# Prompt attention by pairs of heads, in row tiles and column groups, in a two-layer decoder step

## The chip, the cores and the metric

The kernel runs on one core of one Trainium2 chip. The time is device microseconds of one execution of the whole program.

## The reference, cut to what matters

One inference step of a decoder with two layers, for a prompt of 512 tokens and for 8 sequences that add one token each to a paged cache of 1024 (the sample group). Layer 0 mixes tokens with a sparse attention, which keeps the best 256 keys by an indexer's scores (128 for the prompt), and rotates a part of queries and keys. Layer 1 mixes with forgetting attention: the cumulated log of a gate is added to the logits. Both have 16 query heads of 64 numbers in 4 groups, and each group shares one head of keys and values. A gated MLP follows in each layer. For layer 1:

```python
q, k, v, fg = jnp.split(h @ w_in, B_SPLITS, axis=-1)
logf = jax.nn.log_sigmoid(fg.astype(f32) + b_f.astype(f32))
c = jnp.cumsum(logf, axis=1)
...
logits = jnp.einsum('bqkgd,bskd->bkgqs', qg, k) * (HEAD_DIM ** -0.5)
logits = logits + (cq_ - ck_)
p = jax.nn.softmax(jnp.where(causal, logits, -jnp.inf), axis=-1)
o = jnp.einsum('bkgqs,bskd->bqkgd', p, v)
```

A row's cq drops out of the softmax, so the kernel adds only -ck. In layer 0 the mask is made of the scores, and nothing is added. All is f32.

## The kernel before, in words

Each engine has its own program, written out by hand; semaphores order them, and each engine takes its instructions in their order. Per layer the phases are: the projection of keys and values (`pe_head`), in layer 0 the indexer's scores and the choice of keys, the prompt attention (`pe_attn`, `act_attn`, `dve_attn`, `pool_attn`), the sample group's attention, the output projection, the MLP. Between phases all engines wait for each other. Before them lies the load of vectors and the modulation (a product of the weights `w_ada`), which goes on in pieces beside others.

Matrix products with weights are made of f32r products (one pass): ACT splits off the high part of a weight panel (`split_high`, line 523), DVE or POOL the low part (`split_low`, line 529), and three products are summed. Other products are f32, in several passes.

The prompt attention goes over the 4 groups of heads, g, and in each over 16 units u: 4 tiles of 128 queries, qt, times 4 heads, hh. A unit looks at (qt + 1) x 128 keys, so its width is 128, 256, 384 or 512. Group 0 and group 3 are written out, groups 1 and 2 are passes of one loop. In unit u PE does: the logits of u (line 1351), the transpositions of the weights of u - 2 (line 1364), the values of u - 3 (line 1373) and, after the fourth head of a query tile, the transposition of its outputs (line 1384).

- *Logits.* The queries of a group lie in `qst` on 64 partitions, and 16 more hold a selector of heads, `hsel`; the keys lie in `kaug` with the cumulated gate below, scaled, or zeros in layer 0. So one product over 80 rows gives the logits of a head with the forget term.
- *Weights.* DVE adds the mask to the scaled logits and takes the row's bound in one operation (line 1546), ACT takes the exponential and the row's sum (line 1441), PE turns blocks of 128 x 128, ACT copies them (line 1449).
- *Values.* One product for each block of 128 keys: turned weights stand still, 64 columns of a head's values stream. DVE divides the four heads of a tile by their sums (lines 1515, 1517), PE turns the result in two blocks, ACT copies it (line 1455).
- *The next group's queries.* PE has their projection in 16 parts of six products (`pe_qpart`, line 1297), placed by a table from unit to part, `QPARTS`; ACT copies the sums out (`act_raw`, line 1414), layer 0 rotates them (PE line 1312, DVE lines 1498 to 1503), and ACT and DVE copy them to `qst` head by head (`to_qst`, lines 1423 and 1424). POOL copies the sample group's queries (line 1582) and makes the low parts of the weights.
- *In layer 0* DVE also carries the selection of the sample group's keys, 64 steps of one operation over 8 x 1025 numbers (`take`, lines 1527 and 1529), one to a unit.
- *The last group* has no queries to project; there PE turns cached keys of the sample group (`pe_keys`), with four products as filler before each piece (`pe_busy`, line 1324).

Ahead of a layer's head phase POOL fills constants (`pool_fixed`), loads `hsel` by a DMA (line 1051), waits for it, and in layer 1 then gathers the cached log gates, eight transfers (lines 446 and 449). In layer 1 `pe_cum`, `act_cum` and `dve_cum` make the cumulated gate of the prompt.

## Time and profile before

| | |
|---|---|
| Three runs | 1650.27, 1646.24 and 1649.08 us |
| Their median | 1649.08 us |
| Profiled execution | span of 1650.1 us, the time from its first to its last instruction |
| Instructions | 30739 |
| PE busy | 1545.7 us, 94% of the span |
| DVE busy | 746.4 us, 45% |
| ACT busy | 660.7 us, 40% |
| POOL busy | 193.5 us, 12% |

No own time beside its span is given for the profiled execution; the longest of the three runs is 0.2 us longer than that span. The prompt attention of layer 0 lies from 222.0 to 394.5 us of the span, that of layer 1 from 989.7 to 1144.1. Busy time of PE counts a matmul from its issue to its modelled end, so records that follow each other overlap, and the pace of PE is read from start to start.

### The profile page before, as it was taken

The numbers are of one execution on the slowest core, as the hardware profiler recorded it, in microseconds if no ns is written. First come the engines' busy times: TensorE is split into PE (matmuls) and PEld (weight loads), VectorE is DVE, ScalarE is ACT, GpSimd is POOL, SyncE is SP. The second block draws the span as 40 slices with busy tenths as digits, with TensorE's granted clock in tenths as the row PEclk, the third lists the DMA queues.
The fourth block names the chain that finished last, engine by engine and source line by source line (L and its number), as shares of the span: only waits on it lengthen the run. The fifth ranks groups of instructions, "written<-read, shape, count | busy, mean of one in ns | idle before, by whom it ended". The sixth has DMA issues, their size and how long they took to land.

```text
span 1650.1 us, 30739 instructions
## 1 busy us (share of the span) xinstructions
PE 1545.7 (94%) x12320; PEld 1400.0 (85%) x12320; DVE 746.4 (45%) x1515; ACT 660.7 (40%) x1217; POOL 193.5 (12%) x283
## 2 busy tenths in 40 slices
PE   6998778999799999999999979999799999999998
PEld 4884567886599999999999878887599999999998
DVE  1437967774345333333453622222336343444454
ACT  4424344454234334334433535554224333334233
POOL 0131521111010000000000331211010000000012
PEclk9799889999899999999999999999799999999999
DMA  9438630033623455454332130013621232322131
GB/s 290 131 108 272 203 111 26 1 128 125 208 77 122 135 178 166 139 180 134 111 122 71 34 140 26 27 73 130 239 95 60 95 100 78 102 76 90 44 103 52
DMA packets 154561, 189.92 MB, mean 115 GB/s; under 512 B 6805, under 2 KB 148413, under 8 KB 150166
## 3 DMA queue, kind: packets, MB, share of 16 engines
q1 hardware_dynamic: 144930, 147.90, 28.3%
q0 software_dynamic: 5600, 36.44, 5.9%
q10 hardware_dynamic: 3936, 4.24, 0.9%
q8 instruction: 67, 1.10, 0.3%
q14 instruction: 28, 0.23, 0.0%
HBM read 183.92 MB, written 4.83 MB: 114 GB/s over the span
## 4 chain that ended last, share of the span: by engine, by line
PE 79%; DVE 7%; issue 5%; ACT 3%; DMA 3%; POOL 2%; SPq 1%; ACTq 0%; DVEq 0%; POOLq 0%; PEldq 0%
PE ps L545 55%; PE ps L1297 4%; PE ps L1373 3%; PE ps L1351 3%; PE ps L571 2%; PE ps L1318 2%; PE ps L1364 1%; DMA ring<-in_w_ada 1%; PE ps L1603 1%; PE ps L1660 1%; PE ps L1324 1%; PE ps L582 1%; DVE wL L529 1%; DVE rt L688 1%; ACT wH L523 1%
## 5 line engine op out<-in xcount | busy, mean ns | idle before, releaser
L545 PE MATMUL ps<-hH,wH 128*128 128x260 f32 x2608 | 534.1, 286 | 18.8 <-DVEq L416 7.0
L545 PE MATMUL ps<-hH,wL 128*128 128x260 f32 x2608 | 528.3, 284 | 0.0
L545 PE MATMUL ps<-hL,wH 128*128 128x260 f32 x2608 | 527.6, 284 | 0.0
L529 DVE TENSOR_TENSOR wL<-ring,wH 128x1024 fp32r<-128x1024 f32 (+1 forms) x168 | 200.1, 1193 | 528.3 <-ACT wH L523 527.4
L545 PEld LDWEIGHTS ps<-hH,wH 128*128 128x128 f32 x2608 | 405.4, 190 | 28.4 <-issue 12.5
L523 ACT ACTIVATE wH<-ring 128x1024 fp32r<-128x1024 f32 (+1 forms) x182 | 187.8, 1033 | 551.9 <-PE ps L545 530.4
L545 PEld LDWEIGHTS ps<-hH,wL 128*128 128x128 f32 x2608 | 405.0, 190 | 0.0
L545 PEld LDWEIGHTS ps<-hL,wH 128*128 128x128 f32 x2608 | 404.6, 190 | 0.0
L1441 ACT ACTIVATE arena<-arena 128x128 f32<-128x128 f32 (+3 forms) x128 | 72.1, 563 | 131.9 <-DVE arena L1546 131.8
L1373 PE MATMUL ps<-arena 128*128 128x64 f32 (+1 forms) x640 | 90.1, 273 | 15.2 <-ACT arena L1449 8.9
L1373 PEld LDWEIGHTS ps<-arena 128*128 128x128 f32 x640 | 83.2, 195 | 22.3 <-ACT arena L1449 13.1
L1351 PE MATMUL ps<-arena 80*128 (+4 forms) x256 | 94.8, 454 | 5.3 <-DVE arena L1424 2.5
L1546 DVE CUSTOM_DVE_ANT_0 arena<-ps,const 128x128 f32<-128x128 f32 (+3 forms) x64 | 31.3, 489 | 91.4 <-issue 71.0
L1933 POOL COPY arena<-arena 128x10 f32 (+1 forms) x44 | 11.5, 262 | 515.9 <-ACT arena L1836 515.9
L1364 PEld LDWEIGHTS ps<-const,arena 128*128 128x128 f32 x320 | 41.8, 142 | 31.1 <-issue 22.8
L571 PE MATMUL ps<-ring,cT 128*32 128x256 f32 x768 | 54.8, 418 | 9.4 <-DMA ring<-in_w_ada 8.9
L1364 PE MATMUL ps<-const,arena 128*128 128x128 f32 x320 | 57.3, 276 | 0.8 <-ACT arena L1441 0.8
L1297 PE MATMUL ps<-hH,wH 128*128 128x260 f32 x224 | 53.1, 321 | 4.8 <-DVEq L416 3.1
L754 POOL TENSOR_TENSOR rt<-rt,sq 128x520 f32<-128x520 f32 x20 | 26.2, 1309 | 263.5 <-ACT sq L666 262.3
L1449 ACT ACTIVATE arena<-ps 128x128 f32<-128x128 f32 (+3 forms) x128 | 53.8, 420 | 6.8 <-PE ps L1364 6.6
L2014 DVE TENSOR_TENSOR hL<-arena,hH 128x1040 fp32r<-128x1040 f32 (+1 forms) x36 | 52.2, 1478 | 7.2 <-ACT hH L2008 7.2
L1297 PE MATMUL ps<-hH,wL 128*128 128x260 f32 x224 | 48.7, 302 | 0.0
(300 smaller groups left out, 1781.5 us busy)
## 6 DMA issues: line engine op xcount, KB each, us to landing
ring<-in_w_ada SPq DMA_DIRECT2D x48, 1024.0 KB, 8.8
ring<-in_w_up SPq DMA_DIRECT2D x44, 1024.0 KB, 5.1
ring<-in_w_down SPq DMA_DIRECT2D x16, 1024.0 KB, 5.3
ring<-in_w_in_a SPq DMA_DIRECT2D x8, 1024.0 KB, 7.1
ring<-in_w_down SPq DMA_DIRECT2D x8, 768.0 KB, 5.0
ring<-in_w_in_b SPq DMA_DIRECT2D x6, 1024.0 KB, 6.4
ring<-in_w_o_a SPq DMA_DIRECT2D x4, 1024.0 KB, 10.5
ring<-in_w_o_b SPq DMA_DIRECT2D x4, 1024.0 KB, 9.0
```

What stands on the lines that cost most here:

```text
L523: act.activation(wH[:, h, 0:nk, 0:cols], panel_view(s)[:, HK * h:HK * h + nk, 0:cols], ACT.Copy).then_inc(S("w_hi"), 1)
L529: eng.tensor_tensor(wL[:, h, 0:nk, 0:cols], panel_view(s)[:, HK * h:HK * h + nk, 0:cols], wH[:, h, 0:nk, 0:cols].bitcast(F32), ALU.subtrac ...
L545: ins = pe.matmul(ps[:, 2 * p + half, 0:HT], w[:, h, kc, t * P:t * P + P], mov[:, k0 + kc, half * HT:half * HT + HT], start=(first and kc ...
L571: ins = pe.matmul(ps[q:q + 32, bank, 0:PC], cT[:, kc, :], panel_view(s)[:, kc, :], start=(kc < 4), stop=(kc >= 4))
L1297: ins = pe.matmul(ps[:, 2 * QPAIR + half, 0:HT], w[:, h, kc, t * P:t * P + P], mov[:, HK * h + kc, half * HT:half * HT + HT], start=(h + k ...
L1318: ins = pe.transpose(ps[:, bank, n * P:n * P + P], turned_keys(pages, c)[:, n, :], ident)
L1351: pe.matmul(ps[:, u % 2, 0:w], qst[0:K, hh, qt * P:qt * P + P], kaug[0:K, ds(g, 1), 0:w].rearrange("p o t -> p (o t)"), start=True, stop=T ...
L1364: ins = pe.transpose(ps[:, 2 + v % 2, kb * P:kb * P + P], Pr[:, v % 2, kb * P:kb * P + P], ident)
L1373: ins = pe.matmul(ps[:, 4, hh * HD:hh * HD + HD], PT[:, v % 2, kb * P:kb * P + P], Vt[:, kb, ds(gv * HD, HD)], start=(kb == 0), stop=(kb = ...
L1441: act.activation(Pr[:, u % 2, 0:w], Sm[:, u % 2, 0:w], ACT.Exp, bias=nm[:, u:u + 1], scale=-1.0, accum_out=lsum[:, u:u + 1]).then_inc(S("a ...
L1449: act.activation(PT[:, v % 2, 0:w], ps[:, 2 + v % 2, 0:w], ACT.Copy).then_inc(S("at_pt"), 1)
L2014: dve.tensor_tensor(hL[:, k, :], gT[:, g, :], hH[:, k, :].bitcast(F32), ALU.subtract).then_inc(S("g_lo"), 1)
```

## The change

The unit becomes a step, and a step is a pair of heads: 8 steps to a group, 32 in a layer, all written out, s. In step s PE does the logits of s, the transpositions of step s - 1, and in odd steps the values of the query tile k = (s - 3) / 2.

- *Logits:* the pair's queries lie on partitions 0 to 63 and 64 to 127 of a new buffer `qbuf`, double for two groups, in which the projection (and the rotation) leaves them; `to_qst` goes. Keys are kept twice, on both halves (`kdup`). Two products over 64 rows each go to two row tiles and two banks. In layer 1 two one-pass products come first, `pickR` with `cumR`, where `cumR` holds the cumulated gate's high and low part on 64 partitions, and again on the other 64. `hsel`, its load and its wait go.
- *Values:* a block's 64 columns of values stand still, and the turned weights of two heads, 256 columns, stream; heads e and e + 2 go to column group e, and query tiles to two banks by turns. The result lies turned as it is needed. The reciprocals of the sums are spread over 64 columns by POOL (`spread`), turned by PE, copied by ACT in layer 0 and DVE in layer 1 (`spread_rows`), and DVE multiplies by them (`outputs`).
- *Others:* the projection's parts begin with step 0; in layer 0 a step has two `take`; the filler at the cached keys is two products of 512 columns, later one; `act_cum` is one operation in place of four, `dve_cum` has three more; the sample queries' copies wait for one another.

```diff
-        qst = qflat.rearrange("p (h t) -> p h t", h=GR)
+        qbuf = qflat.rearrange("p (b a t) -> p b a t", b=2, a=2)
-        kaug = kflat.rearrange("p (g t) -> p g t", g=NKV)
+        kdup = kflat.rearrange("p (g t) -> p g t", g=NKV)
...
-        PT = part(2 * SEQ).rearrange("p (b c) -> p b c", b=2)
-        On = part(2 * PC).rearrange("p (b c) -> p b c", b=2)
+        PT = part(GR * SEQ).rearrange("p (h c) -> p h c", h=GR)
+        rlb = part(2 * PC).rearrange("p (b c) -> p b c", b=2)
+        rlx = part(2 * PC).rearrange("p (b c) -> p b c", b=2)
...
             for kb in range(QT):
+                for q in range(4):
+                    ins = pe.matmul(ps[32 * q:32 * q + 32, 0, kb * P:SEQ], lf[:, kb:kb + 2, :].rearrange("p t h -> p (t h)"),
+                                    const[:, K_TRI + 384:K_TRI + 384 + SEQ - kb * P], start=(kb == 0), stop=(kb == QT - 1))
...
+            act.activation(cumR[:, :], ps[:, 0, :], ACT.Copy, scale=-1.0 / SCALE).then_inc(S("cum_hi"), 1)
...
+            dve.wait_ge(S("cum_hi"), 1)
+            dve.tensor_copy(pickR[:, :], const[:, K_SUM:K_SUM + NH])
+            for q in (32, 96):
+                ins = dve.scalar_tensor_tensor(out=cumR[q:q + 32, :], in0=ps[q:q + 32, 0, :], scalar=-1.0 / SCALE,
+                                               in1=cumR[q:q + 32, :].bitcast(F32), op0=ALU.mult, op1=ALU.subtract)
+            ins.then_inc(S("cum_lo"), 1)
...
-            pool.dma_start(qst[HD:HD + NH, :, 0:SEQ], I["hsel"]).then_inc(S("in_hsel"), 16)
-            pool.wait_ge(S("in_hsel"), 16 * (l + 1))
...
+                    for e in range(2):
+                        for lo in (0, HD):
+                            in_turn(pool, pool.tensor_copy(kdup[lo:lo + HD, 2 * t + e, 0:SEQ], src[HD * e:HD * e + HD, 0:SEQ]))
...
-        QPARTS = ({3: (0, 1), 4: (2, 3), 5: (4, 5), 6: (6, 7), 10: (8, 9), 11: (10, 11, 12), 12: (13, 14, 15)},
-                  {3: (0, 1), 4: (2, 3), 5: (4, 5), 6: (6,), 7: (7,), 9: (8, 9), 10: (10, 11), 11: (12, 13), 12: (14, 15)})
+        NST = 2 * QT
+        NSTEP = NKV * NST
+        QPARTS = ({0: (0, 1, 2), 1: (3, 4), 2: (5, 6, 7), 4: (8, 9, 10), 5: (11, 12), 6: (13, 14, 15)},
+                  {0: (0, 1, 2), 1: (3,), 2: (4, 5, 6), 3: (7,), 4: (8, 9, 10), 5: (11, 12), 6: (13, 14), 7: (15,)})
...
-            pe_busy(pe, 2 * QPAIR + m % 2, 4)
+            pe_busy(pe, 2 * QPAIR + m % 2, 2 if m < 8 else 1)
...
+            def logits(s):
+                g, qt, t = s // NST, s % NST // 2, s % 2
                 w = (qt + 1) * P
+                if s % NST < 2:
+                    q_ready(pe, l, n0 + g, t)
+                if s:
+                    pe.wait_ge(S("at_sm"), U0 + 2 * s)
+                if l == 1:
+                    for e in range(2):
+                        lo, h = HD * e, g * GR + 2 * t + e
+                        pe.matmul(ps[:, e, 0:w], pickR[lo:lo + HD, h:h + 1].to_broadcast([HD, P]), cumR[lo:lo + HD, 0:w], start=True, stop=False)
+                for e in range(2):
+                    lo = HD * e
+                    ins = pe.matmul(ps[:, e, 0:w], qbuf[lo:lo + HD, g % 2, t, qt * P:qt * P + P], kdup[lo:lo + HD, g, 0:w],
+                                    start=(l == 0), stop=True)
+                ins.then_inc(S("at_s"), 1)
+            def turns(s):
+                qt = s % NST // 2
+                for e in range(2):
+                    pe.wait_ge(S("at_p"), U0 + 2 * s + e + 1)
+                    if s:
+                        pe.wait_ge(S("at_pt"), U0 + 2 * (s - 1) + e + 1)
                     for kb in range(qt + 1):
+                        ins = pe.transpose(ps[:, 2 + e, kb * P:kb * P + P], Pr[:, e, kb * P:kb * P + P], ident)
                     ins.then_inc(S("at_tr"), 1)
+            def values(k):
+                g, qt, bank = k // QT, k % QT, 4 + k % 2
+                pe.wait_ge(S("at_pt"), U0 + 4 * k + 4)
+                if k >= 2:
+                    pe.wait_ge(S("at_on"), Q0 + k - 1)
+                for kb in range(qt + 1):
+                    for e in range(2):
+                        ins = pe.matmul(ps[HD * e:HD * e + HD, bank, 0:2 * P], Vt[:, kb, g * HD:g * HD + HD],
+                                        PT[:, e:GR:2, kb * P:kb * P + P], start=(kb == 0), stop=(kb == qt))
+                ins.then_inc(S("at_o"), 1)
+                pe.wait_ge(S("at_rx"), Q0 + k + 1)
+                for t in range(2):
+                    ins = pe.transpose(ps[:, bank, 2 * P + t * P:2 * P + t * P + P], rlx[:, k % 2, t * P:t * P + P], ident)
+                ins.then_inc(S("at_otr"), 1)
             for t in range(2):
                 if l == 0:
+                    pe_qrot(pe, 0, n0, t, sq)
                 else:
                     for part in range(8):
                         pe_qpart(pe, "q1", 0, n0, 8 * t + part)
+            if l == 1:
+                pe.wait_ge(S("cum_lo"), 1)
+                pe.wait_ge(S("lf_past"), 2)
+            for s in range(NSTEP + 2):
+                g, x = s // NST, s % NST
+                if s < NSTEP:
+                    logits(s)
+                if 1 <= s <= NSTEP:
+                    turns(s - 1)
+                if s % 2 == 1 and s >= 3:
+                    values((s - 3) // 2)
+                if g + 1 < NKV:
+                    for part in QPARTS[l].get(x, ()):
+                        pe_qpart(pe, f"q{l}", g + 1, n0 + g + 1, part)
+                    if l == 0 and x in (3, 7):
+                        pe_qrot(pe, g + 1, n0 + g + 1, x // 4)
+                elif s < NSTEP:
+                    if x == 0:
+                        pe.wait_ge(S("at_pair"), n0 * 2 + 2 * NKV + 1)
+                    for m in (2 * x, 2 * x + 1):
+                        pe_keys(pe, l, m)
...
+        def spread_rows(eng, copy, l, k):
+            eng.wait_ge(S("at_otr"), l * NSTEP // 2 + k + 1)
+            copy(rlb[:, k % 2, :], ps[:, 4 + k % 2, 2 * P:4 * P]).then_inc(S("at_rb"), 1)
...
+            split_high(act, f"q{l}", 1, 0, 0)
+            for s in range(NSTEP + 3):
+                g, x = s // NST, s % NST
+                if l == 0 and g + 1 < NKV and x in (3, 7):
+                    act_raw(act, l, g + 1, x // 4)
+                if l == 1 and g + 1 < NKV and x == 4:
+                    act_raw(act, l, g + 1, 0)
+                if l == 1 and 1 <= g < NKV and x == 0:
+                    act_raw(act, l, g, 1)
+                if s < NSTEP:
+                    weights(s)
+                if l == 0 and s % 2 == 0 and s >= 4:
+                    spread_rows(act, lambda out, x: act.activation(out, x, ACT.Copy), l, (s - 4) // 2)
+                if 1 <= s <= NSTEP:
+                    turned_weights(s - 1)
+                if x == 0 and g + 1 < NKV:
+                    split_high(act, f"q{l}", g + 1, 0, 1)
+                if x == 6 and g + 2 < NKV:
+                    split_high(act, f"q{l}", g + 2, 0, 0)
+                if g == NKV - 1 and x < NST:
+                    for m in (2 * x, 2 * x + 1):
+                        act_keys(act, l, m)
...
+            def sums(k):
+                dve.wait_ge(S("at_p"), U0 + 4 * k + 4)
+                c = k % QT * GR
                 dve.reciprocal(rl[:, c:c + GR], lsum[:, c:c + GR]).then_inc(S("at_rl"), 1)
+            def outputs(k):
+                g, c = k // QT, k % QT * P
+                dve.wait_ge(S("at_rb"), Q0 + k + 1)
+                dve.tensor_tensor(OT[:, 2 * g:2 * g + 2, c:c + P], ps[:, 4 + k % 2, 0:2 * P].rearrange("p (t c) -> p t c", t=2),
+                                  rlb[:, k % 2, :].rearrange("p (t c) -> p t c", t=2), ALU.mult).then_inc(S("at_on"), 1)
...
+            for s in range(NSTEP + 3):
+                g, x = s // NST, s % NST
+                if s < NSTEP:
+                    logits(s)
+                if s % 2 == 0 and 2 <= s <= NSTEP:
+                    sums((s - 2) // 2)
+                if l == 0 and s < NSTEP:
+                    take(2 * s)
+                    take(2 * s + 1)
+                if s % 2 == 0 and s >= 4:
+                    if l == 1:
+                        spread_rows(dve, dve.tensor_copy, l, (s - 4) // 2)
+                    outputs((s - 4) // 2)
+                if l == 0 and x in (3, 7) and g + 1 < NKV:
+                    rope(g + 1, x // 4)
...
+            def spread(k):
+                n, c = k + l * NKV * QT, k % QT * GR
+                pool.wait_ge(S("at_rl"), n + 1)
+                if k >= 2:
+                    pool.wait_ge(S("at_otr"), n - 1)
+                pool.tensor_copy(rlx[:, k % 2, :].rearrange("p (h d) -> p h d", h=GR), rl[:, c:c + GR].unsqueeze(2).to_broadcast([P, GR, HD]))                    .then_inc(S("at_rx"), 1)
+                pool.wait_ge(S("at_rx"), n + 1)
+            split_low(pool, f"q{l}", 1, 0, 0)
+            split_low(pool, f"q{l}", 1, 0, 1)
+            for j in range(3):
+                slot, _, full = fill(f"K{l}", 0, j)
+                pool.wait_ge(S(full_name(f"K{l}", slot)), full)
+            samples(0)
+            for g in range(2, NKV):
+                for qt in range(QT - 1):
+                    spread(QT * (g - 2) + qt)
+                split_low(pool, f"q{l}", g, 0, 0)
+                spread(QT * (g - 1) - 1)
+                samples(g - 1)
+                split_low(pool, f"q{l}", g, 0, 1)
```

How it moves instructions. On PE in layer 1, units 12 and 13 of a written-out group (512 keys), before (`ps` is PSUM, `arena` the SBUF):

```order
L1351 MATMUL ps<-arena 128x512 [waits at_sm]
L1364 MATMUL ps<-const,arena 128x128 [waits at_pt,at_p]
L1364 MATMUL ps<-const,arena 128x128 x2
L1373 MATMUL ps<-arena 128x64 [waits at_pt]
L1373 MATMUL ps<-arena 128x64 x2
L1351 MATMUL ps<-arena 128x512 [waits at_sm]
L1364 MATMUL ps<-const,arena 128x128 [waits at_pt,at_p]
L1364 MATMUL ps<-const,arena 128x128 x3
L1373 MATMUL ps<-arena 128x64 [waits at_pt]
L1373 MATMUL ps<-arena 128x64 x2
```

and step 7 of a group after, in which the second pair of that query tile is computed:

```order
L1363 MATMUL ps<-cumR,pickR 128x512 [waits at_sm]
L1363 MATMUL ps<-cumR,pickR 128x512
L1366 MATMUL ps<-arena 128x512 x2
L1378 MATMUL ps<-const,arena 128x128 [waits at_pt,at_p]
L1378 MATMUL ps<-const,arena 128x128 x3
L1378 MATMUL ps<-const,arena 128x128 [waits at_pt,at_p]
L1378 MATMUL ps<-const,arena 128x128 x3
L1389 MATMUL ps<-arena 64x256 [waits at_on,at_pt]
L1389 MATMUL ps<-arena 64x256 x5
L1394 MATMUL ps<-const,arena 128x128 [waits at_rx]
L1394 MATMUL ps<-const,arena 128x128
```

Before, one head's logits, turns and values took turns, each with its wait; now four products follow one wait, then come the turns of two heads, then the values of a whole query tile (eight products in all) and, behind a wait for POOL's copy, the reciprocals' turns.

On DVE in layer 0, two units of 384 keys before (ISA is the reduction, MEMSET carries waits):

```order
L1546 ISA arena<-ps,arena 128x384
L1546 ISA arena 128x1
L424 MEMSET scrap 1x1 [waits tk_step]
L1529 MATCH_REPLACE arena<-small,arena 8x1025
L424 MEMSET scrap 1x1 [waits at_sm,at_p,at_s]
L1546 ISA arena<-ps,arena 128x384
L1546 ISA arena 128x1
L424 MEMSET scrap 1x1 [waits tk_step]
L1527 MAX small<-arena 8x8
```

and a step of 384 keys after:

```order
L425 MEMSET scrap 1x1 [waits at_sm,at_p,at_s]
L1523 ISA arena<-ps,arena 128x384
L1523 ISA arena 128x1
L425 MEMSET scrap 1x1 [waits at_sm,at_p]
L1523 ISA arena<-ps,arena 128x384
L1523 ISA arena 128x1
L425 MEMSET scrap 1x1 [waits tk_step]
L1544 MAX small<-arena 8x8
L425 MEMSET scrap 1x1 [waits tk_step]
L1546 MATCH_REPLACE arena<-small,arena 8x1025
```

Reduction and selection took turns; now two reductions follow each other, the second waiting for the first, and then come two steps of the selection.

On POOL, the start of layer 1's attention before:

```order
L1582 COPY arena<-arena 64x4 [waits at_q]
L1582 COPY arena<-arena 64x4 x7
L529 TENSOR_TENSOR wL<-ring,wH 128x1024 [waits w_hi,at_qall]
L529 TENSOR_TENSOR wL<-ring,wH 128x1024 [waits w_hi]
L1582 COPY arena<-arena 64x4 [waits at_q]
L1582 COPY arena<-arena 64x4 x7
L529 TENSOR_TENSOR wL<-ring,wH 128x1024 [waits w_hi,at_qall]
```

and after:

```order
L530 TENSOR_TENSOR wL<-ring,wH 128x1024 [waits w_hi] x2
L1585 COPY arena<-arena 64x4 [waits at_raw,past_full2,past_full1,past_full0]
L1585 COPY arena<-arena 64x4 [waits pool_step] x7
L1598 COPY arena<-arena 128x256 [waits at_rl,at_qall]
L1598 COPY arena<-arena 128x256 [waits at_rl,at_rx]
L1598 COPY arena<-arena 128x256 [waits at_otr,at_rl,at_rx]
L530 TENSOR_TENSOR wL<-ring,wH 128x1024 [waits w_hi,at_rx]
L1598 COPY arena<-arena 128x256 [waits at_otr,at_rl]
L1585 COPY arena<-arena 64x4 [waits at_raw,at_rx]
L1585 COPY arena<-arena 64x4 [waits pool_step] x7
```

The split of the second group's weights stood behind the first copies of sample queries and now stands ahead of them; the copies now wait for gathers too, and the spreads stand between, once ahead of a split and once behind it.

## Rows read from the trace of the kernel before

**Rows 1.** Spans of the cores: span, mean granted clock.

```profile
core 0: 1650.1 us, clock 0.960
```

**Rows 2.** Windows by group of heads: length, busy PE, PEld, DVE, ACT, POOL; clock.

```profile
263.30:307.30 44.00, 39.02 (x268) 33.58 (x266) 33.15 (x105) 21.18 (x59) 5.81 (x12) 0.96 0.09 25
...
351.60:394.50 42.90, 41.40 (x318) 36.80 (x317) 31.72 (x103) 26.40 (x73) 5.46 (x11) 1.00 0.32 123
...
1027.00:1064.80 37.80, 36.61 (x258) 32.03 (x257) 11.05 (x58) 20.84 (x59) 5.75 (x11) 0.95 0.09 29
```

**Rows 3.** Timeline of layer 1, PE: start, us, line, op, shape, count.

```profile
1016.26 1.02 PE L1351 MATMUL ps<-arena 80*128 80x512 f32 x2
1017.12 0.49 PE L1364 MATMUL ps<-const,arena 128*128 128x128 f32 x3
1017.45 0.78 PE L1373 MATMUL ps<-arena 128*128 128x64 f32 x6
1018.06 0.39 PE L1384 MATMUL ps<-const,arena 128*128 128x128 f32 x2
1018.21 0.48 PE L1297 MATMUL ps<-hH,wH 128*128 128x260 f32 x2
...
1019.72 1.02 PE L1351 MATMUL ps<-arena 80*128 80x512 f32 x2
```

**Rows 4.** Timeline of the score stage, PE, row tiles and column groups.

```profile
154.20 1.13 PE L1112 MATMUL ps<-arena 64*128 64x512 f32 x4
155.26 1.08 PE L1101 MATMUL ps<-arena 64*64 64x512 f32 x4
156.26 1.07 PE L571 MATMUL ps<-ring,cT 128*32 128x256 f32 x16
157.27 0.61 PE L582 MATMUL ps<-const,sq 128*128 128x9 f32 x4
```

**Rows 5.** Timeline of layer 1's sample stage, PE.

```profile
1147.91 3.81 PE L1603 MATMUL ps<-ring,arena 128*32 128x512 f32 x32
1151.66 0.55 PE L1318 MATMUL ps<-const,kmore 128*128 128x128 f32 x3
```

**Rows 6.** Lines of layer 0's attention, DVE: count, busy us, mean ns, idle.

```profile
L1527 DVE MAX8 small<-arena 8x8 f32<-8x1025 f32 x32 | 38.8, 1212 | 0.1
...
L1529 DVE MATCH_REPLACE8 arena<-small,arena 8x1025 f32<-8x1025 f32 x31 | 37.2, 1200 | 0.0
...
L1546 DVE CUSTOM_DVE_ANT_0 arena<-ps,arena 128x128 f32<-128x128 f32 (+3 forms) x63 | 30.3, 481 | 34.3 <-issue 34.1
...
L1517 DVE TENSOR_TENSOR arena<-ps,arena 128x256 f32<-128x256 f32 x14 | 6.0, 426 | 0.5
...
L1500 DVE TENSOR_TENSOR sq<-ps,const 128x520 f32<-128x520 f32 x6 | 4.1, 690 | 2.0 <-PE ps L1312 2.0
```

**Rows 7.** Timeline of layer 1's first group, POOL and PE.

```profile
992.55 4.67 POOL L529 TENSOR_TENSOR wL<-ring,wH 128x1024 fp32r<-128x1024 f32 x2 [1.80 <-ACT wH L523]
...
997.79 0.77 PE L1351 MATMUL ps<-arena 80*128 80x256 f32 x2
```

**Rows 8.** Chain that ended last, ahead of layer 1's attention: start, us, what.

```profile
940.54 5.14 DMA arena<-in_hsel
...
955.66 2.52 DMA ring<-in_cache_logf_b,idx
...
963.83 0.65 PE ps L945 x4
```

**Rows 9.** Timeline of the gate product's sums, PE.

```profile
954.78 0.21 PE L839 MATMUL ps<-const,arena 128*8 128x16 f32 x2
```

**Rows 10.** Windows of 4 us in layer 0; clock is third from last.

```profile
266.00:270.00 4.00, 2.06 (x14) 1.46 (x13) 3.96 (x14) 3.78 (x11) 2.36 (x1) 1.00 0.00 0
270.00:274.00 4.00, 3.56 (x17) 3.27 (x18) 1.55 (x7) 0.74 (x4) 2.37 (x1) 0.64 0.00 0
...
286.00:290.00 4.00, 2.31 (x18) 1.89 (x17) 3.76 (x12) 2.14 (x7) 0.00 (x0) 1.00 0.00 0
```

More of the change, by code:

```diff
@@ L875, in act_cum @@
             act.wait_ge(S("gate_pe"), 4)
-            for g in range(NKV):
-                act.activation(kaug[HD:HD + NH, g, 0:SEQ], ps[HD:HD + NH, 0, :], ACT.Copy, scale=const[HD:HD + NH, K_HG + g:K_HG + g + 1])
+            act.activation(cumR[:, :], ps[:, 0, :], ACT.Copy, scale=-1.0 / SCALE).then_inc(S("cum_hi"), 1)
             act.wait_ge(S("gate_pe"), 3)
@@ L1376, in pe_units @@
-                if u == 0 and not first:
-                    logits(u)
-                v = u - 5
-                if (v >= 0 or not first) and v < NU and v % GR == GR - 1:
-                    qt = v % NU // GR
-                    pe.wait_ge(S("at_on"), n * QT + (v // GR + 1))
-                    pe.wait_ge(S("at_ot"), n * QT + (v // GR + 1))
-                    for t in range(2):
-                        ins = pe.transpose(ps[:, 5, t * P:t * P + P], On[:, qt % 2, t * P:t * P + P], ident)
-                    ins.then_inc(S("at_otr"), 1)
@@ L1522, in take, with logits @@
-            def take(n, step):
-                dve.wait_ge(S("tk_step"), n * NU + (step + 1))
+            def logits(s):
+                qt = s % NST // 2
+                w = (qt + 1) * P
+                mask = maskP[:, qt, 0:w] if l == 0 else const[:, K_CAU + SEQ - w:K_CAU + SEQ]
+                dve.wait_ge(S("at_s"), N0 + s + 1)
+                for e in range(2):
+                    u = s % NST * 2 + e
+                    if s:
+                        dve.wait_ge(S("at_p"), U0 + 2 * (s - 1) + e + 1)
+                    if s or e:
+                        dve.wait_ge(S("at_sm"), U0 + 2 * s + e)
+                    settle(dve)
+                    dve.tensor_tensor_reduce(Sm[:, e, 0:w], ps[:, e, 0:w], mask, -SCALE, 3e38, ALU.add, ALU.min, nm[:, u:u + 1])\
+                        .then_inc(S("at_sm"), 1)
@@ L1525, in take @@
+            def take(step):
+                dve.wait_ge(S("tk_step"), step + 1)
                 settle(dve, 1)
@@ new lines, in late @@
+            def late(x):
+                gather_rows(pool, late_keys(x).rearrange("p j c -> p (j c)"), K, 4 + x).then_inc(S(f"late_k{x}"), 16)
+            for k in range(QT * (NKV - 2), QT * NKV):
+                spread(k)
+                if k == QT * (NKV - 2) + 1:
+                    gather(pool, f"K{l}", 0, 3, K, 3)
+                if k == QT * (NKV - 1) - 1:
+                    slot, _, full = fill(f"K{l}", 0, 3)
+                    pool.wait_ge(S(full_name(f"K{l}", slot)), full)
+                    samples(NKV - 1)
+                    pool.wait_ge(S("w_used"), used(f"q{l}", 3, 0))
+                    late(0)
+                    late(1)
+                if k == QT * (NKV - 1):
+                    late(2)
+                    late(3)
```

247 lines of the change are left out of this document (58 added, 189 removed).

## The prediction

> **What bounds the kernel now.** Read first the span [rows 1] and then the time of each group of heads in the two prompt attentions [rows 2], because the change lies there. A middle group of layer 0 takes 44.0 us with PE busy for 39.0 and DVE for 33.2; one of layer 1 takes 37.8 with PE busy for 36.6 and DVE for 11.1. So layer 1 is PE's. In layer 0, DVE carries the sample group's selection beside the logits, and neither engine is idle for long.
>
> PE's work in a group is summed from the timeline of one unit of 512 columns in layer 1 [rows 3], start to start, at full clock. Logits: 0.86 us at 512 columns, so 0.86 x (1/4 + 2/4 + 3/4 + 1) x 4 heads = 8.6. Transpositions of weights: three in 0.33, so 40 in 4.4. Values: six records, two to a block of 128 keys, in 0.61, so 40 blocks in 8.1. Four turned outputs at 0.2: 0.8. Sixteen parts of the next query projection, two in 1.51: 12.0. Sum 33.9, and the group takes 37.8: 3.9 are waits and half clock.
>
> **The change, part by part.**
>
> *Logits in two row tiles.* The nearest rows are in the score stage of this kernel, where two products over 64 rows go to two row tiles: both, at 512 columns each, take 1.06 us until the next product starts [rows 4]. That is one stream of 0.86 and 0.20 of entry, not two streams. A pair so costs 0.86 x w/512 + 0.20, and two pairs at four widths 5.9 us. Layer 1 adds the forget term in one pass in place of four: a quarter of the streaming, 0.05 to 0.21, and 0.1 of entry, sum 1.9. Bounds: streams one after the other add 4.3 for the logits and 1.1 for the forget term; no entry takes off 2.4.
>
> *Values in two column groups.* Now 64 output columns stand still and two heads' 256 columns stream. Eight products of 256 columns in four column groups take 1.01 us, two rounds [rows 4]; sixteen of 512 columns in four groups take 3.75, or 0.94 a round [rows 5]. So a block costs 0.47 to 0.50; I take 0.5 and 10 blocks make 5.0 instead of 8.1. One after the other they would cost 0.86 a block, as much as now.
>
> *Sum on PE, layer 1:* 5.9 + 1.9 + 4.4 + 5.0 + 0.8 + 12.0 = 30.0, that is 3.9 less than 33.9. The copies into the place of the queries go, and the projection's parts start at step 0 of a group instead of unit 3, so of the 3.9 of waits I leave 1.5: 31.5 a group, 6.3 less than 37.8.
>
> Does the new order expose a wait? Between two logits PE has the turns, half a values group and one to three parts, at least 1.9 us; DVE's two reductions need 1.6 at 512 columns [rows 6] (0.48 is the mean over the widths), and the weights' copies on ACT run beside the next logits. Covered, if closely. What is late next is ACT's copy of the turned weights, a few tenths.
>
> *Layer 1.* In the first group the two splits on POOL take 4.67 us from 992.55, and the fifth head's logits come at 997.79 [rows 7]. The changed order asks for the first split before step 0's parts, so PE waits there with everything behind it: logits of step 1 stand after those parts. I find step 2 at the same time as now, and only the six steps behind it gain: 5. Two middle groups: 12.6. The last group: 3.9 of products and 1.9 of filler ahead of the key transpositions (4096 columns fewer, at 0.12 us per 260 [rows 3]), less an estimated 1.4 for a longer tail: 4.4. Layer 1: **22.0 less**.
>
> *Layer 0.* DVE's work in a group: 16 reductions at 0.48, 7.7; eight maxima and eight replacements at 1.21 and 1.20, 19.3; four outputs at 0.43, 1.7; two rotations of three products at 0.69, 4.1 [rows 6]. That is 32.8, in line with the 33.2 of [rows 2]; for read-outs, divisions and the wait of a pair's second reduction for its first I add an estimated 2.4: 35.2. PE would need 30.0, less 1.9 of forget term, and 1.8 for two rotations of 520 columns at the logits' rate: 29.9. So DVE bounds it. PE's largest stretch, the odd step after a wide group (turns, four blocks of values, parts), is about 4.5 against DVE's 3.2 there, but the logits of the next step go out early in DVE's step, so part is made up. I leave 3.8 of waits: 39.0, 5.0 less than 44.0. First group 3 (its start waits for the split too), two middle 10, the last (31.1 of DVE, waits, a tail of 6.5; 41.1 against 42.9 [rows 2]) 1.8. Layer 0: **14.8 less**.
>
> *No transfer of the head selector.* In layer 1 it holds POOL for 5.14 us ahead of eight gathers, whose last lands at 958.18, about 5.1 later for it, and the gate follows [rows 8]. But the same gate wants PE's sums of the gate product, which end at 954.99 [rows 9], some 3.2 before the last gather's landing now, and the transpositions that follow stand behind PE's projection and ACT's copies, so I estimate that they move by 1.6, from 963.83. **1.6 less**; bounds 0 and 3.2. In layer 0 POOL then waits for the modulation anyway: nothing.
>
> *Nothing:* the doubled key copies on POOL (ahead of a barrier for which POOL waits already), the low part of the sums on DVE (beside the first projection), the cumulated sums in four column groups (as [rows 5]). If that cover were gone, 1 to 2 us each. POOL also gets a copy for each values group; PE waits for it, and on POOL it stands behind a split of 2.3 [rows 7]. The sums are ready three steps ahead, so this hides; uncovered it is one split a group, 16 in all.
>
> *A rule against the change.* Between row tiles, the whole array and column groups PE changes six times in two steps. What the rows show of such a change is 0.20 for the pair of 1.06 [rows 4], and little at the column groups; the sum above has one for each logits pair and some of 0.1 a values group. The Trainium skill, TensorEngine Tiling (Array Packing), Key Properties, says that a change of tiling mode, not merely of tile, drains the engine. By it, at 0.20 each time, a pair of steps would cost 0.7 more, and the sum would be some 16 us smaller.
>
> *Sum:* 22.0 + 14.8 + 1.6 = 38.4 off the span of 1650.1 [rows 1], 1611.7. The median of the runs lies 1.0 under that span: **1611**.
>
> **Rivals.**
>
> *Emptying and chains.* Every change of tile shape costs 0.20, 0.7 in a pair of steps; all 16 pairs of layer 1 pay it, 11 us, and half of layer 0's, 5; with single logits banks a few more tenths of waits a step come on top. For it: the pair shows 0.20. Against it: the column groups show next to none. 38 less 18: 1630. The drain rule cited above leads here.
>
> *DVE and PE without waits.* Layer 0 at DVE's 35.2 and layer 1 at PE's 30.0: some 18 more, 1593. Against it: one bank for each head of the pair.
>
> *The pairs don't pair.* Streams one after the other: PE's work in layer 1 would be 33.9 + 1.9 and entries, the waits saved cancel that, 1649. [Rows 4, 5] speak against it.
>
> *Slower: PE's clock falls in layer 0.* PE would have 30 of 39 us to do with gaps of up to 2.5 beside the rotations. Each us of PE work at 1.2 GHz instead of 2.4 costs one more. From 266 to 270 PE is busy for 2.06 us of 4, and then the granted clock is 0.64; from 286 to 290 it is busy for 2.31, and the clock stays at 1.00 [rows 10]. So the trace holds both outcomes behind loads much alike. Layer 0 has 125 us of PE work and 28 of slack, and the whole gain is 38: slower than now once over 66 us of it run at 1.2 GHz. At three quarters: 1678.
>
> **How the numbers follow.** Forecast (1597 to 1625) 0.60; emptying and chains (1625 to 1640) 0.16; no waits (below 1597) 0.12; no pairing 0.05; slower by the clock 0.07. A change of under 0.3%, 5 us, can't be told from none. Faster 0.88, same 0.05, slower 0.07. The range takes the forecast's case with its unknown prices and most of the first rival, and leaves out the tails: 1596 to 1636.
>
> **What would show it.** Pairs of logits at 1.0 to 1.1 us at 512 columns and a block of values at 0.5, start to start; a middle group of layer 1 at 31 to 32 us and of layer 0 at 38 to 40, there with DVE busy nearly throughout; the first group's step 2 no earlier than now; the gate's gathers 5 us earlier, the attention of layer 1 some 1.6. Wrong would be a clock under 0.9 in middle groups, PE waiting for POOL's copy, or pairs of twice the stream.

## The result, and the profile after

Over four runs the changed kernel takes 1588.7 us (1587.44 to 1590.97), the kernel before 1648.46 beside it: ratio 0.9628, 95% interval 0.9608 to 0.9649, 59.8 us less. The forecast was 1611, the range 1596 to 1636: right in direction, too small, and the time lies below the range. The span, against [rows 1] (that execution took 1588.61 in all):

```profile
core 0: 1586.7 us, clock 0.971
```

Stretches of the two profiled executions, between the same instructions of PE, in us. They sum to 63.4, 3.6 more than the medians differ by. In each execution that has both numbers the span is 1.7 to 1.9 under the time; by that estimate the profiled one of before, with a span of 1650.1, took some 1652, 3.4 above its median.

| stretch | before | after | less | forecast |
|---|---|---|---|---|
| to layer 0's first rotation | 215.5 | 213.1 | 2.4 | 0 |
| from there to the end of its first group | 48.4 | 40.2 | 8.1 | 3 |
| layer 0, two middle groups | 88.3 | 71.0 | 17.3 | 10 |
| layer 0, last group | 42.4 | 39.8 | 2.6 | 1.8 |
| sample stages of layers 0 and 1 | 47.5, 44.2 | 43.9, 42.3 | 5.5 | 0 |
| layer 1, head up to the gate | 31.2 | 29.6 | 1.6 | 1.6 |
| layer 1, first projection and first group | 54.5 | 48.2 | 6.4 | 5 |
| layer 1, two middle groups | 75.4 | 61.2 | 14.2 | 12.6 |
| layer 1, last group | 41.7 | 36.9 | 4.8 | 4.4 |
| all else | | | 0.5 | 0 |
| sum | | | 63.4 | 38.4 |

The windows that answer to [rows 2], columns as there: both middle groups of layer 0, its last, a middle one of layer 1.

```profile
253.33:288.49 35.16, 32.17 (x226) 23.08 (x225) 32.52 (x103) 19.59 (x57) 7.85 (x14) 1.00 0.10 31
288.49:324.28 35.79, 32.24 (x226) 23.07 (x225) 32.80 (x103) 18.93 (x56) 6.44 (x14) 1.00 0.09 31
324.28:364.07 39.79, 34.54 (x235) 23.08 (x235) 33.34 (x104) 26.91 (x73) 7.32 (x17) 1.00 0.30 107
...
1015.71:1046.32 30.61, 30.61 (x233) 22.79 (x232) 11.67 (x60) 17.87 (x52) 6.45 (x14) 1.00 0.11 36
```

In layer 1 PE is busy without a gap. In layer 0 DVE is busy for 32.5 of 35.2, and the clock of the middle groups is full where it was 0.92 to 0.96. A second profile of the changed kernel has 35.17 for the first of these groups, and for the second 36.65 at a lower clock; the middle groups of layer 1 are 30.6 in both:

```profile
287.92:324.57 36.65, 33.65 (x225) 24.21 (x225) 33.10 (x103) 19.14 (x56) 6.42 (x14) 0.95 0.09 30
```

So a difference of under 1 us in a group of layer 0 is not told from none, and what part of layer 0's gain the fuller clock has is not separated.

PE's timeline in layer 1, as in [rows 3], the two steps of 512 columns:

```profile
1037.95 0.50 PE L1363 MATMUL ps<-cumR,pickR 64*128 64x512 f32 x2
1038.29 1.02 PE L1366 MATMUL ps<-arena 64*128 64x512 f32 x4
1039.24 0.88 PE L1378 MATMUL ps<-const,arena 128*128 128x128 f32 x6
1039.87 0.48 PE L1301 MATMUL ps<-hH,wH 128*128 128x260 f32 x2
1040.19 0.40 PE L1301 MATMUL ps<-hL,wH 128*128 128x260 f32 x2
...
1041.82 1.02 PE L1366 MATMUL ps<-arena 64*128 64x512 f32 x4
1042.77 1.09 PE L1378 MATMUL ps<-const,arena 128*128 128x128 f32 x8
1043.79 1.52 PE L1389 MATMUL ps<-arena 128*64 128x256 f32 x12
1045.24 0.44 PE L1394 MATMUL ps<-const,arena 128*128 128x128 f32 x2
```

Start to start: a pair's forget terms 0.34, its logits 0.95, three blocks of values 1.45, 0.48 each: within 0.11 of the forecast's prices. What it lacked stands where one kind of product follows another: six turns ahead of full-array products take 0.63, eight ahead of the values 1.02 instead of 0.84 (8 times 0.105); the values cost 0.14 beyond 0.435 a block, and a pair of logits 0.09 beyond 0.86. So a change between whole array, row tiles and column groups costs 0.09 to 0.18. The projection's first products take 0.32 instead of 0.24 behind turns that use the whole array as well, so that 0.08 is not a change of tiling. Read so at every width, a group is 5.2 of logits, 2.0 of forget terms, 4.9 of turns, 4.9 of values, 0.8 of reciprocals and 12.9 of projection: 30.7, and it takes 30.6.

### The profile page after: what moved, and what is told of

It is laid out like the page before. It is cut to its first block, busy times and chain, and to the rows that moved or that the text cites. A ratio compares the mean times of both kernels' runs of the same rounds, so it can differ in the third digit from the quotient of the medians.

```text
span 1586.7 us, 29749 instructions
## 1 busy us (share of the span) xinstructions
PE 1489.6 (94%) x12008; PEld 1314.0 (83%) x12008; DVE 750.5 (47%) x1518; ACT 646.6 (41%) x1182; POOL 213.4 (13%) x320
## 4 chain that ended last, share of the span: by engine, by line
PE 78%; DVE 10%; issue 5%; ACT 2%; DMA 2%; POOL 1%; ACTq 0%; SPq 0%; DVEq 0%; POOLq 0%; PEldq 0%
PE ps L546 58%; PE ps L1301 3%; DVE arena L1546 2%; PE ps L572 2%; DMA ring<-in_w_ada 1%; PE ps L1323 1%; PE ps L1389 1%; PE ps L1378 1%; DVE arena L1523 1%; PE ps L1698 1%; PE ps L1366 1%; PE ps L1641 1%; PE ps L583 1%; PE ps L652 1%; DVE wL L530 1%
## 5 line engine op out<-in xcount | busy, mean ns | idle before, releaser
L546 PE MATMUL ps<-hL,wH 128*128 128x260 f32 x2608 | 527.0, 284 | 0.0
L546 PEld LDWEIGHTS ps<-hH,wH 128*128 128x128 f32 x2608 | 404.3, 190 | 27.5 <-issue 12.5
L1378 PEld LDWEIGHTS ps<-const,arena 128*128 128x128 f32 x320 | 34.3, 141 | 32.3 <-issue 26.5
L1301 PEld LDWEIGHTS ps<-hH,wH 128*128 128x128 f32 x224 | 36.6, 202 | 19.2 <-issue 10.5
L1378 PE MATMUL ps<-const,arena 128*128 128x128 f32 x320 | 49.7, 284 | 2.8 <-ACT arena L1464 2.8
L1366 PE MATMUL ps<-arena 64*128 64x128 f32 (+3 forms) x256 | 50.1, 470 | 0.1
L1464 ACT ACTIVATE arena<-ps 128x128 f32<-128x128 f32 (+3 forms) x128 | 48.2, 429 | 3.7 <-PE ps L1389 3.0
L1301 PE MATMUL ps<-hL,wH 128*128 128x260 f32 x224 | 47.2, 294 | 0.0
```

Source lines behind the costliest of these rows:

```text
L546: ins = pe.matmul(ps[:, 2 * p + half, 0:HT], w[:, h, kc, t * P:t * P + P], mov[:, k0 + kc, half * HT:half * HT + HT], start=(first and kc ...
L1301: ins = pe.matmul(ps[:, 2 * QPAIR + half, 0:HT], w[:, h, kc, t * P:t * P + P], mov[:, HK * h + kc, half * HT:half * HT + HT], start=(h + k ...
L1366: ins = pe.matmul(ps[:, e, 0:w], qbuf[lo:lo + HD, g % 2, t, qt * P:qt * P + P], kdup[lo:lo + HD, g, 0:w], start=(l == 0), stop=True)
L1378: ins = pe.transpose(ps[:, 2 + e, kb * P:kb * P + P], Pr[:, e, kb * P:kb * P + P], ident)
L1464: act.activation(PT[:, 2 * (s % 2) + e, 0:w], ps[:, 2 + e, 0:w], ACT.Copy).then_inc(S("at_pt"), 1)
```

## The experiments

Each time is given as a ratio to the kernel before, run beside it on the same chip; the changed kernel's is 0.9628, and what lies over or under that is told in us of 1648. The intervals reach some 0.2% to 0.3% to either side, so small terms are read from stretches of the trace.

**What sets layer 0's pace.** First the selection is spread, one step behind each reduction:

```diff
                         .then_inc(S("at_sm"), 1)
+                    if l == 0:
+                        take(2 * s + e)
...
-                if l == 0 and s < NSTEP:
-                    take(2 * s)
-                    take(2 * s + 1)
```

> Layer 0 alone is edited: one step of the sample selection stands behind each of a pair's two reductions, where the changed kernel has both behind the second. DVE's work is the same. Theory A (layer 0 is DVE's work in a row; PE's long steps don't show, because two selection steps of 2.4 us run behind a pair's reductions while PE goes ahead): only 1.2 us are left behind the second reduction, PE's long odd steps come through, 1 us at two to four steps of a group, groups of 37 to 39 us in place of 35.2 to 35.8, 8 to 15 us slower. Rival B (layer 0 is paced by PE, whose work fell and whose clock is at full speed): no change, within 2 us. Layer 1 the same by both.

0.9637 (0.962 to 0.9654), 1.5 us slower: A's 8 to 15 is refuted, and the total alone would fit B. The middle groups take 36.5 and 36.9, the last 42.3, the first 1.5 less. In the first of the two middle groups DVE waits twice for PE's logits, 4.9 us in sum, where the changed kernel's has one wait of 1.0 (shown below):

```profile
262.77 0.42 DVE L1523 CUSTOM_DVE_ANT_0 arena<-ps,arena 128x256 f32<-128x256 f32 x1 [3.58 <-issue]
279.83 0.69 DVE L1523 CUSTOM_DVE_ANT_0 arena<-ps,arena 128x512 f32<-128x512 f32 x1 [1.30 <-issue]
```

Such waits are what A expects (in the first of them PE itself waits 1.14 for a split of POOL's), but the group is only 1.3 longer: much under A's size. Next the three lines with a minus above go, with the later wait for the last step, and nothing comes in, so the kernel leaves the selection out:

> The 64 steps of the sample group's selection in layer 0 are left out, so the sample group's mask is not that of the reference. Theory A: DVE's 19.3 us of a group go, and the group falls to PE's work, 29.9 by the sum and about 1 of entries: 30 to 32 us in place of 35.2 to 35.8, 12 to 20 us faster in all. Rival B (PE paces already): at most 2 us a group, under 8 in all. A third way, a chain of logits, reduction, exponential, transposition and copy that neither engine's work sets: groups stay over 33.5. Layer 1 is the same by all.

0.9541 (0.9522 to 0.9561), 14.4 us faster, as A says and B (under 8) does not. A middle group is PE's then:

```profile
250.77:282.51 31.74, 31.55 (x226) 23.01 (x225) 15.75 (x62) 19.64 (x57) 7.84 (x14) 1.00 0.11 34
```

Then the order again, with both steps of the selection (`take(2 * s)` and `take(2 * s + 1)`, where e is 0) between the reductions:

> Layer 0 alone: both selection steps of a pair stand between its two reductions, so nothing runs on DVE behind the second one while PE makes the next logits. DVE's work is the same. If the 2.4 us behind the reductions are what hides PE's long steps, as the run with one step on either side (1.2 us a group for 1.2 us less) and the two runs that take DVE work away suggest: DVE now waits for each pair of logits, 0.6 to 1.3 us a step with the signals, and PE's long odd steps come through: groups of 41 to 46 us in place of 35.2 to 35.8, 25 to 40 slower in all, back near the kernel before. If the order doesn't matter and only DVE's sum does: under 2 a group.

0.982 (0.9795 to 0.9844), 31.6 us slower; layer 0's groups take 42.9, 40.6, 42.1 and 50.6. In a middle group DVE's work is the same 32.2, and the waits are there. The window of that group, and from DVE's timeline three of its six entries with idle time ahead of them (in brackets, with the releaser):

```profile
260.67:301.31 40.64, 32.41 (x225) 23.03 (x225) 32.18 (x103) 19.40 (x57) 7.82 (x14) 1.00 0.09 27
```

```profile
266.40 0.42 DVE L1539 TENSOR_TENSOR arena<-ps,arena 128x256 f32<-128x256 f32 x1 [0.74 <-ACT arena L1482]
...
272.59 0.42 DVE L1523 CUSTOM_DVE_ANT_0 arena<-ps,arena 128x256 f32<-128x256 f32 x1 [2.88 <-issue]
...
292.13 0.69 DVE L1523 CUSTOM_DVE_ANT_0 arena<-ps,arena 128x512 f32<-128x512 f32 x1 [1.34 <-ACT arena L1455]
```

With three more of 0.84 to 1.06, they sum to 7.8. Four of the six, 3.6 us, are for ACT's copy of the reciprocals (line 1482). The 2.88 and the 1.34 end with PE's next logits, which begin at 271.83 and 290.95; the exponential that the second is put down to had ended at 291.54. So the selection behind the reductions hides both the logits and the reciprocals' way through POOL, PE and ACT. The changed kernel's middle group has one such entry:

```profile
263.98 0.42 DVE L1523 CUSTOM_DVE_ANT_0 arena<-ps,arena 128x256 f32<-128x256 f32 x1 [1.02 <-issue]
```

Last, two of a rotation's three products go to POOL; DVE keeps the one that reads PSUM:

```diff
+                if not first:
+                    dve.wait_ge(S("at_rot"), n * 2 + (t + 1))
+                    dve.wait_ge(S("at_rope"), n * 2 + t)
+                    dve.tensor_tensor(v520(sq[:, 1, :]), pair(QPAIR), v520(const[:, K_SIN:K_SIN + TOK]), ALU.mult).then_inc(S("at_pair"), 1)
+                    return
...
+                pool.tensor_tensor(sq[:, 0, :], x, const[:, K_COS:K_COS + TOK], ALU.mult).then_inc(S("at_rp"), 1)
+                pool.wait_ge(S("at_rp"), n * 2 + (t + 1))
+                pool.wait_ge(S("at_pair"), n * 2 + (t + 2))
+                pool.tensor_tensor(x, sq[:, 0, :], sq[:, 1, :], ALU.add).then_inc(S("at_rope"), 1)
```

> Two of the three products of each rotation in the groups of layer 0 go from DVE to POOL. If layer 0 is DVE's work in a row: DVE has 2.8 us a group less, the three groups with a rotation go from 35.2 to 35.9 down to 32.5 to 33.5, above the floor that the run without the selection showed (31.7); 6 to 9 us faster. Rival 1: layer 0 is not DVE's: under 2. Rival 2: POOL's products at about 1.3 us each come late or hold DVE's up: same or slower.

0.9593 (0.9566 to 0.9619), 5.8 us faster; groups of 33.9, 33.1, 33.1 and 38.0, 8.5 less in sum. Lines of layer 0, POOL's two products and DVE's:

```profile
L1606 POOL TENSOR_TENSOR arena<-sq 128x520 f32<-128x520 f32 x6 | 7.9, 1313 | 16.6 <-DVE sq L1502 16.6
L1603 POOL TENSOR_TENSOR sq<-arena,const 128x520 f32<-128x520 f32 x6 | 7.7, 1292 | 6.2 <-ACT arena L1435 6.2
```

```profile
L1502 DVE TENSOR_TENSOR sq<-ps,const 128x520 f32<-128x520 f32 x6 | 4.1, 677 | 0.0
```

DVE's product stays at 0.68, its selection at 1.21 and 1.20 [rows 6]. The Trainium skill, Perfetto Trace Analysis, Optimizing Scalar/DVE Operations, says that GpSimd and VectorE share a read port of SBUF, so that moving work between them might not help. In this run DVE's operations in the groups did not get longer, and the move helped. None of the long ones that stay takes both operands from SBUF. Where one does, the two engines do collide: the changed kernel has POOL's first split of layer 0's attention earlier, beside DVE's last product of the first rotation, and that product takes 2.29 in place of 0.70, the time before the change, where the two don't meet:

```profile
217.72 2.35 POOL L530 TENSOR_TENSOR wL<-ring,wH 128x1024 fp32r<-128x1024 f32 x1
218.35 2.29 DVE L1507 TENSOR_TENSOR arena<-arena,rt 128x520 f32<-128x520 f32 x1
```

```profile
220.34 0.70 DVE L1503 TENSOR_TENSOR arena<-arena,rt 128x520 f32<-128x520 f32 x1
```

In eleven of the twelve profiles with the new attention such a product meets the split; it takes 1.56 to 2.80 and ends about 0.56 behind the split's end each time. With the copies put back (below) they don't meet, and none of these products is longer than 0.70. PE waits for the same split then, so what this costs in all is not shown.

**Whether tiles run side by side.** The two loops of the values change places:

```diff
-                for kb in range(qt + 1):
-                    for e in range(2):
+                for e in range(2):
+                    for kb in range(qt + 1):
```

> The values of a query tile are issued column group after column group, where the changed kernel alternates the two groups block by block, so that streams of one column group follow each other. Work and layout are the same. If the alternation is what makes two products run side by side, a block costs 0.86 in place of 0.47, 10 blocks a group 3.9 more. Theory A: layer 1, which is PE's, 3.9 a group, 15 to 16 in all; layer 0 has about 4 us of PE to spare and shows at most 1 a group: 15 to 20 us slower. Rival B (both layers paced by PE): 3.9 in each of eight groups, 29 to 31 slower. If products of two column groups do not run side by side at all: no change.

0.9679 (0.9663 to 0.9696), 8.4 us slower: 1.4 a middle group of layer 1; in layer 0 0.5 more than in the first profile, too little to tell. Both expectations were too high. The values of four, two and three blocks in layer 1:

```profile
1022.85 2.86 PE L1389 MATMUL ps<-arena 128*64 128x256 f32 x16
...
1038.58 1.09 PE L1389 MATMUL ps<-arena 128*64 128x256 f32 x8
...
1047.25 2.00 PE L1389 MATMUL ps<-arena 128*64 128x256 f32 x12
```

Two blocks take 1.02 as before, three 1.93 in place of 1.45, four 2.80 in place of 1.88. In units of 0.435 that is two, four and six products in a row where the two groups one after the other would be four, six and eight. So the second group's products still begin beside the last two of the first. The records of the four blocks, two to a product, agree: four start one by one until 1023.6, the next eight in twos until 1024.5, and four one by one again. The pair of logits is taken apart by one head's turns:

```diff
-                if s < NSTEP:
-                    logits(s)
-                if 1 <= s <= NSTEP:
-                    turns(s - 1)
+                for e in range(2):
+                    if s < NSTEP:
+                        logits(s, (e,))
+                    if 1 <= s <= NSTEP:
+                        turns(s - 1, (e,))
```

> A pair's two logits (in layer 1 with their forget terms) are issued with the transpositions of one head of the step before between them, so no two row tiles stand next to each other; all else is the same. Streams then follow each other: two pairs at four widths 8.6 in place of 5.2 to 5.9, and 8 more changes between row tiles and whole array at 0.10 to 0.17. Theory A: layer 1 4 to 5 a group, 16 to 20 in all; layer 0 has PE to spare, 0 to 2 a group: 16 to 28 slower. Rival B: 4 to 5 in each of eight groups, 32 to 40 slower. If pairs give nothing by running side by side: under 5.

0.9949 (0.9932 to 0.9966), 52.9 us slower: 8.4 a middle group of layer 1, 4.4 in layer 0, which is PE's then (39.0 busy of 39.7). I had left the second forget term out and taken the price before the change, without entries, for a product alone. One head alone takes what the pair took, here 0.34 and 0.94:

```profile
1083.35 0.50 PE L1363 MATMUL ps<-cumR,pickR 64*128 64x512 f32 x1
1083.69 1.02 PE L1366 MATMUL ps<-arena 64*128 64x512 f32 x2
1084.63 0.66 PE L1379 MATMUL ps<-const,arena 128*128 128x128 f32 x4
```

**The smaller parts.** The copies of the queries are put back, each tile over itself:

```diff
+            for lo in (0, HD):
+                x = qbuf[lo:lo + HD, g % 2, t, :]
+                ins = copy(x, x)
```

> The changed kernel with the copies of the projected queries put back, each tile in two halves over itself, the first by ACT and the second by DVE, with PE and POOL waiting for them as before the change. If the copies' removal is the term that the prediction left out at the layers' starts: the stretch from the first rotation to the first logits of layer 0 goes from 4.3 to about 6.5 us, that from the first projection of layer 1 to its first logits from 14.2 to about 17.3; layer 0's groups, DVE's, get 0.7 to 1.4 longer each, layer 1's 0 to 1: 8 to 13 us slower in all. Rival: the starts moved by the modulation's loads and the clock; then these two stretches stay within 0.5 of the changed kernel's and the time within 5.

0.9694 (0.9664 to 0.9723), 10.9 us slower, within the 8 to 13. The first logits of layer 1 come 2.2 later (16.4 behind the projection's start); layer 0's start moves by 0.5 only. Its later groups take 38.1, 36.4 and 42.5, the first and the last of these at a clock of 0.96. So copies like those that went cost 10.9 of the 59.8 when they come back. A load like the head selector's:

```diff
+            pool.dma_start(qflat.rearrange("p (h t) -> p h t", h=GR)[HD:HD + NH, :, 0:SEQ],
+                           I["x_prompt"][0][0:2 * NH, :].rearrange("(h r) (a c) -> h (r a) c", r=2, a=2)).then_inc(S("in_hsel"), 16)
+            pool.wait_ge(S("in_hsel"), 16 * (l + 1))
```

> The changed kernel with a load of the head selector's size and POOL's wait for it put back ahead of both layers; nothing reads it. As predicted: layer 1's head gets 1.6 us longer up to the transposition behind the gate (29.6 to 31.2), layer 0 nothing; in all 1 to 2. Rival: the load also comes ahead of the modulation's panels at the program's start, and the first rotation of layer 0 goes from 213.1 to 215 or more; 3 to 4.5 in all.

0.9656 (0.9626 to 0.9685), 4.6 us slower, the rival's size. (Two other semaphores are merged to free one for the load.) At the program's start, where the panels of the modulation are being loaded, the first product with the keys' weights starts at 55.46 with the load (55.68 and 55.60 in two profiles before the change), at 53.4 to 54.2 in the eleven without it; here with it, and in the changed kernel:

```profile
55.46 0.77 PE L546 MATMUL ps<-hH,wH 128*128 128x260 f32 x2 [2.12 <-DVE hL L779]
```

```profile
53.71 0.77 PE L546 MATMUL ps<-hH,wH 128*128 128x260 f32 x2 [2.12 <-DVE hL L779]
```

The chain that ended last there waits for a panel of `w_ada`, which lands at 46.37 with the load and at 44.62 in the changed kernel:

```profile
34.60 11.77 DMA ring<-in_w_ada
```

```profile
33.88 10.74 DMA ring<-in_w_ada
```

It lands at 46.4 to 46.6 in the three profiles with such a load and at 44.3 to 45.1 in the eleven without. Load and wait came back together, so which of them holds the panel up is not shown. The rival's other sign did not come: the first rotation is at 214.5, not 215 or later, and without the load it lies between 210.9 and 214.8. So of the 4.6 us 1.8 are placed, at the first product. In layer 1 the load (4.57 instead of 5.14 in [rows 8]) is on the chain again, but the head is only 0.2 longer. Two orders ahead of the first groups:

```diff
-                for t in range(2):
-                    act_raw(act, l, 0, t)
+                act_raw(act, l, 0, 0)
             split_high(act, f"q{l}", 1, 0, 0)
+            if l == 1:
+                act_raw(act, l, 0, 1)
...
+            if l == 0:
+                split_low(pool, f"q{l}", 1, 0, 0)
             for j in range(3):
                 gather(pool, f"K{l}", 0, j, K, j)
```

> Only orders change: in layer 1 ACT splits the first half of the second group's weights before it copies the second half of the first group's queries, and in layer 0 POOL makes the low part of that half before it issues three gathers of cached keys. If PE's wait in the first groups is for this split: layer 1's first group 34.0 goes to 30.6 to 31.5, layer 0's 35.9 to 35 or less; 3 to 5 us faster. If it waits for the second half or the queries too: under 1.5.

0.9643 (0.9616 to 0.9669): by the time nothing gained, against the 3 to 5 expected. In the trace both first groups are shorter, 33.7 and 32.1 in place of 35.9 and 34.0 (35.0 and 34.1 in the second profile); in this profile the start and the sample stages were longer by as much. The wait is real; the changed kernel in its first groups:

```profile
220.22 0.77 PE L1301 MATMUL ps<-hH,wH 128*128 128x260 f32 x2 [1.98 <-POOL wL L530]
...
955.63 0.77 PE L1301 MATMUL ps<-hH,wH 128*128 128x260 f32 x2 [3.92 <-POOL wL L530]
```

**Together, and both kernels once more.**

> The early splits and the rotation on POOL together. By the stretches of the two runs: layer 0's first group 2, each of its groups 2 to 2.7, layer 1's first group 2 less than in the changed kernel: 9 to 12 us faster than it. If the splits' gain is taken up elsewhere, as the time of their own run suggests: 4 to 7.

1580.03 us, 0.9565 (0.9545 to 0.9584), against 1590.96 of the changed kernel beside it: 10.9 us faster, the best of this study. First groups of 32.8 and 31.1, middle ones of layer 0 33.1.

> The changed kernel once more, as the measure for the other runs of this call: 0.961 to 0.965 of the kernel before; its sample stages show whether the 43.9 and 42.3 us of its first profile, against 47.6 and 44.2 before the change, come back or vary by 2 us from one execution to the next.

0.9628 (0.9608 to 0.9649) again. Its sample stages take 46.2 and 42.3.

> The kernel before, for a second profile of it: first products of layer 0 at 55 to 56 us and sample stages of 44 to 48 if these belong to the program; sample stages of 43 to 46 if the first profile was long there by chance. The gate's chain in layer 1's head again about 1.5 longer than without the load, or nearer 0.2 as with a load of that size put back.

One run, 1654.56 us. Sample stages of 47.05 and 44.17, windows with the clock third from last:

```profile
397.22:444.27 47.05, 38.29 (x288) 19.24 (x289) 16.59 (x34) 12.35 (x18) 7.54 (x8) 0.82 0.65 236
1146.66:1190.83 44.17, 35.63 (x287) 18.74 (x287) 16.44 (x33) 12.46 (x18) 7.54 (x8) 0.82 0.67 247
```

The head of layer 1 is long again, 1.4 over the changed kernel's, with a load of 5.0 and one gather of 1.87 among the eight.

## Why the prediction fell short

- *The step that failed: "I leave 3.8 of waits: 39.0" in layer 0.* DVE's work was estimated at 35.2, and the groups take 35.2 and 35.8 (35.2 and 36.6 in the second profile): the bound was right, and of the waits about 1 us is there. That 35.2 is met to the digit is partly luck: 2.4 of it were an estimate for gaps, and the first middle group has 2.6 of DVE idle, 1.0 of them one wait. DVE has two steps of the selection behind a pair's reductions, and in that time PE makes the next logits and the reciprocals come in; the same work without that lead takes 5 to 11 us more a group. The forecast saw it ("part is made up") and priced it too low. The first group was given 3 because of the split, and gained 8.1: 2.2 of it lie ahead of its first logits, of which the copies, put back, returned 0.5, and behind them DVE is busy for 32.3 of 35.9. In sum layer 0 gave 28.0, not 14.8. The whole shortfall between the profiles is 25.0 (63.4 against 38.4): 13.2 in layer 0, 5.5 in the sample stages, 3.4 in layer 1, 2.4 at the start and 0.5 elsewhere.
- *Layer 1* was sized: 25.4 against 22.0. The products' prices held within 0.11 at 512 columns. The 1.5 of waits left in a group were none; in their place turns and projection cost 1.4 more than in the sum, where one kind of product follows another, and the logits 0.7 less. The first group's step 2 comes no earlier than before (25.1 behind the projection's start, 25.4 then), as said; the projection's first split is waited for 3.9.
- *"In layer 0 nothing" for the head selector* missed some 2 us at the first product: the load stands among the panels at the start. By the first rotation the profiles spread too far to tell them apart. In layer 1 the 1.6 came out as forecast between the profiles, and only 0.2 came back with another load of its size. That term's size is not settled.
- *The sample stages* were not in the sum, so their part of the gain is outside the forecast's mechanism. Their code is the same. Before they take 47.1 to 47.5 and 44.2, over the twelve profiles with the new attention 43.7 to 46.6 and 42.3 to 44.0, with the granted clock between 0.81 and 0.92. What moves the clock there was not tried and stays open.
- *The rivals.* A cost at each change of tiling is real, 0.09 to 0.18, but small and in place of waits, so it did not bring 1630; the Trainium skill's rule cited in the forecast (TensorEngine Tiling (Array Packing), Key Properties) agrees with the trace in kind. "No waits", 1593, was nearest. Pairs do pair. The clock did not fall as in the slower rival: 1.00 in the middle groups of the first profile, 0.95 in one of the second. Nor does PE wait for POOL's copy in any of them.

## What to carry to other kernels

Where two engines hand work back and forth, ask what the slower one has to do behind its last hand-over in a step: where that covered the other's answer, as here, the step cost the slower one's work and hardly a wait, and a sum of its work was the better forecast. Work that others don't wait for belongs there, not between the hand-overs. When a load goes, look also at the loads that it stood among, not only at who waits for it.

## What the runs showed of the hardware

One product over 64 rows and 512 columns takes 0.95 us from start to start, alone or beside its pair in the other row tile. Products of two column groups overlapped in full when they alternated (four blocks in 1.88 us) and in part when one group was issued behind the other (2.80 us): the second group's first products ran beside the last two of the first group's. A DVE product of 128 x 520 with two operands in SBUF, 0.70 us otherwise, took up to 2.80 us beside a POOL operation of 2.35 us and ended 0.56 us behind it.
